# Two weight chunks in one transfer: rows of 8 to 10 KB and a ring allotted by pairs

## What was changed

Chunks 2m and 2m+1 are one transfer. In DRAM the two chunks of a pair lie side by side, so that a partition's row is 2048 or 2560 columns (8 or 10 KB; 2656 in the first block) instead of 1024 or 1536; the weights of the last projection are laid out in the same way. The ring is allotted in pairs, a transfer waits until both chunks below it are free, and 8 semaphores signal landings, one for each pair. Splits and matmuls work chunk by chunk as before, and free them one by one.

```diff
-LANDED = 16
+LANDED = 8
...
-OFFSET = np.cumsum([0] + [P * k.width for k in CHUNKS if k.kind != "out"]).tolist()
+PAIRED = [CHUNKS[c].width + CHUNKS[c + 1].width for c in range(0, N, 2)]
+OUT_AT = START[B_OUT] // 2
+OFFSET = np.cumsum([0] + [P * w for w in PAIRED[:OUT_AT]]).tolist()
...
-RAW_AT, RAW_FREE = ring([k.width for k in CHUNKS], RAW_COLS)
+PAIR_AT, PAIR_FREE = ring(PAIRED, RAW_COLS)
+RAW_AT = [PAIR_AT[c // 2] + (CHUNKS[c - 1].width if c % 2 else 0) for c in range(N)]
...
     def landed(c):
-        return raw_landed[c % LANDED], 16 * (c // LANDED + 1)
+        return raw_landed[c // 2 % LANDED], 16 * (c // 2 // LANDED + 1)
...
-    def source(c):
-        k = CHUNKS[c]
-        if k.kind != "out":
-            return weights[OFFSET[c]:OFFSET[c + 1]].rearrange("(p w) -> p w", p=P)
-        return w_out[k.block - B_OUT, k.kt]
+    def source(m):
+        if m < OUT_AT:
+            return weights[OFFSET[m]:OFFSET[m + 1]].rearrange("(p w) -> p w", p=P)
+        return w_out[m - OUT_AT]
...
-            for c in range(N):
-                if RAW_FREE[c]:
-                    sp.wait_ge(weights_free, RAW_FREE[c])
-                sp.dma_start(raw[:, raw_place(c)], source(c)).then_inc(landed(c)[0], 16)
-                if c % 2 == 0 and c // 2 + 1 < X_PIECES:
-                    load_x(c // 2 + 1)
+            for m in range(N // 2):
+                if PAIR_FREE[m]:
+                    sp.wait_ge(weights_free, 2 * PAIR_FREE[m])
+                sp.dma_start(raw[:, pair_place(m)], source(m)).then_inc(landed(2 * m)[0], 16)
+                if m + 1 < X_PIECES:
+                    load_x(m + 1)
```

More of the change, by code:

```diff
@@ L154 @@
 CMP_AT = next(c for c, k in enumerate(CHUNKS) if k.kind == "compress")
-OFFSET = np.cumsum([0] + [P * k.width for k in CHUNKS if k.kind != "out"]).tolist()
+PAIRED = [CHUNKS[c].width + CHUNKS[c + 1].width for c in range(0, N, 2)]
+OUT_AT = START[B_OUT] // 2
+assert N % 2 == 0 and START[B_OUT] % 2 == 0
+OFFSET = np.cumsum([0] + [P * w for w in PAIRED[:OUT_AT]]).tolist()
 SPLITS = np.cumsum([k.kind != "compress" for k in CHUNKS]).tolist()
@@ L176 @@
 RAW_COLS, HI_COLS = 10240, 6144
-RAW_AT, RAW_FREE = ring([k.width for k in CHUNKS], RAW_COLS)
+PAIR_AT, PAIR_FREE = ring(PAIRED, RAW_COLS)
+RAW_AT = [PAIR_AT[c // 2] + (CHUNKS[c - 1].width if c % 2 else 0) for c in range(N)]
 HI_AT, HI_FREE = ring([k.width if k.kind != "compress" else 0 for k in CHUNKS], HI_COLS)
-assert all(c - free < LANDED for c, free in enumerate(RAW_FREE))
+assert all(m - free < LANDED for m, free in enumerate(PAIR_FREE))
 LEAVE, TURN, USE_ACT, USE_DVE, USE_HI, USE_LO = 3, 4, 7, 8, 9, 10
@@ L363, in landed, with pair_place @@
     def landed(c):
-        return raw_landed[c % LANDED], 16 * (c // LANDED + 1)
-    def source(c):
-        k = CHUNKS[c]
-        if k.kind != "out":
-            return weights[OFFSET[c]:OFFSET[c + 1]].rearrange("(p w) -> p w", p=P)
-        return w_out[k.block - B_OUT, k.kt]
+        return raw_landed[c // 2 % LANDED], 16 * (c // 2 // LANDED + 1)
+    def pair_place(m):
+        return slice(PAIR_AT[m], PAIR_AT[m] + PAIRED[m])
+    def source(m):
+        if m < OUT_AT:
+            return weights[OFFSET[m]:OFFSET[m + 1]].rearrange("(p w) -> p w", p=P)
+        return w_out[m - OUT_AT]
     def tile_range(b, first):
@@ L397, in _ @@
             sp.dma_start(vec[:], small).then_inc(vec_landed, 16)
-            for c in range(N):
-                if RAW_FREE[c]:
-                    sp.wait_ge(weights_free, RAW_FREE[c])
-                sp.dma_start(raw[:, raw_place(c)], source(c)).then_inc(landed(c)[0], 16)
-                if c % 2 == 0 and c // 2 + 1 < X_PIECES:
-                    load_x(c // 2 + 1)
-                if c == 2 * X_PIECES:
+            for m in range(N // 2):
[4 more added lines that the diff above has]
+                    load_x(m + 1)
+                if m == X_PIECES:
                     sp.dma_start(tab[:, 0:C_BAND], table[:, 0:C_BAND]).then_inc(tab_landed, 16)
                     sp.dma_start(tab[0:NEAR, C_BAND:C_END], table[0:NEAR, C_BAND:C_END]).then_inc(band_landed, 16)
-                if c == END[B_LAST_IN] + LANDED:
+                if m == (END[B_LAST_IN] + 16) // 2:
                     sp.wait_ge(weights_free, END[B_LAST_IN] + 1)
@@ L1224, in chunk @@
         return np.concatenate(columns, axis=1)
-    weights = np.concatenate([chunk(k).ravel() for k in CHUNKS if k.kind != "out"])
+    weights = np.concatenate([np.concatenate([chunk(CHUNKS[2 * m]), chunk(CHUNKS[2 * m + 1])], axis=1).ravel()
+                              for m in range(OUT_AT)])
     half_cols = D // HALVES
-    w_outs = [blocks(w_out[:, h * half_cols:(h + 1) * half_cols]) for h in range(HALVES)]
+    w_outs = [np.ascontiguousarray(blocks(w_out[:, h * half_cols:(h + 1) * half_cols])
+                                   .reshape(KT, 2, P, WIDTH).transpose(0, 2, 1, 3)).reshape(KT, P, 2 * WIDTH)
+              for h in range(HALVES)]
     small = np.concatenate([
```

## The program it belongs to

```python
def hybrid_layer(x, ...):
    h = rms_norm(x, norm_g)
    proj = h @ w_in                        # 4096 x 19504
    pool_u, pool_z, q, nsa_z, kc, vc, ks, vs, kw, vw, nsa_g, merge_g = jnp.split(proj, split_points(), axis=-1)
    pool_out = pool_mixer(pool_u, pool_w, pool_scale) * jax.nn.silu(pool_z)
    ...
    o = jax.vmap(nsa_sequence)(q, kc, vc, ks, heads(vs), kw, heads(vw), gates)
    nsa_out = o * jax.nn.silu(nsa_z)
    gm = jax.nn.sigmoid(merge_g.reshape(B, T, N_MERGE, D_MODEL) + merge_bias)
    y = gm[:, :, 0] * (pool_out @ w_pool_up) + gm[:, :, 1] * (nsa_out @ w_nsa_up)
    return x + (y.astype(x.dtype) @ w_out)
```

## Where the time went without the edit

| what | before |
|---|---|
| time, median of 3 | 1383.17 us |
| span of the profiled execution, slowest core | 1366.1 us |
| PE busy | 1175.3 us (86%) |
| DVE busy | 1054.7 us (77%) |
| ACT busy | 897.8 us (66%) |
| DMA, mean over the span | 319 GB/s, 435.43 MB |
| DMA packets, of them under 8 KB | 105860, 105792 |
| chain that ended last | DMA 34%, PE 32%, DVE 18%, ACT 11% |

### Its profile

The page is one execution under the profiler, slowest core; times in us unless marked ns, Lnnn a source line. Parts: engine busy times, 40 slices in busy tenths (PEclk is TensorE's granted clock), DMA queues, the critical chain, the costliest instruction groups (busy, mean ns, idle before and its releaser), DMA issues.

```text
span 1366.1 us, 13825 instructions; the slowest of 8 cores (1348.2 to 1366.1 us)
## 1 busy us (share of the span) xinstructions
PE 1175.3 (86%) x4999; PEld 875.4 (64%) x4999; DVE 1054.7 (77%) x917; ACT 897.8 (66%) x911; POOL 197.2 (14%) x150
## 2 busy tenths in 40 slices
PE   2799889898989899999999898888888888888777
PEld 2577667676768676767667676666656556655544
DVE  6977777777775778777777788777787877788887
ACT  4557667666664666676666676766676766677665
POOL 6500000000000000000000001000077777300000
PEclk9699999999999999999999999999999999899999
DMA  8689999999999999999999999999998988799997
GB/s 289 223 282 333 334 325 337 322 325 333 323 339 323 336 331 314 343 335 317 334 336 335 337 340 319 325 321 318 328 342 301 309 302 287 261 334 334 330 334 258
DMA packets 105860, 435.43 MB, mean 319 GB/s; under 512 B 11760, under 2 KB 12224, under 8 KB 105792
## 3 DMA queue, kind: packets, MB, share of 16 engines
q1 hardware_dynamic: 105792, 434.54, 95.5%
HBM read 433.97 MB, written 0.52 MB: 318 GB/s over the span
## 4 chain that ended last, share of the span: by engine, by line
DMA 34%; PE 32%; DVE 18%; ACT 11%; issue 3%; POOL 2%; ACTq 0%; SPq 0%; DVEq 0%
DMA raw<-weights 29%; PE ps L986 14%; DVE w_lo L675 14%; PE ps L1000 10%; ACT w_hi L493 9%; DMA raw<-w_out 5%; PE ps L973 3%; DVE act L681 2%; PE ps L1022 2%; POOL w_lo L475 1%; PE ps L935 1%; POOL bias L457 1%; PE ps L1158 1%; DMA vec<-small 0%; ACT s L581 0%
## 5 line engine op out<-in xcount | busy, mean ns | idle before, releaser
L675 DVE TENSOR_TENSOR w_lo<-raw,w_hi 128x1024 fp32r<-128x1024 f32 (+4 forms) x711 | 952.8, 1372 | 261.8 <-ACT w_hi L493 257.6
L493 ACT ACTIVATE w_hi<-raw 128x1024 fp32r<-128x1024 f32 (+3 forms) x711 | 814.8, 1172 | 351.6 <-DMA raw<-weights 279.2
L986 PE MATMUL ps<-w_hi,act 128*128 128x512 f32 x896 | 305.7, 423 | 121.2 <-DVE w_lo L675 112.6
L986 PE MATMUL ps<-w_lo,act 128*128 128x512 f32 x896 | 288.5, 404 | 0.0
L986 PEld LDWEIGHTS ps<-w_hi,act 128*128 128x128 f32 x896 | 159.5, 194 | 199.4 <-DVE w_lo L675 156.1
L1000 PE MATMUL ps<-w_hi,act 128*128 128x512 f32 x768 | 250.8, 408 | 0.0
L986 PEld LDWEIGHTS ps<-w_lo,act 128*128 128x128 f32 x896 | 172.8, 193 | 42.0
L1000 PEld LDWEIGHTS ps<-w_hi,act 128*128 128x128 f32 x768 | 154.0, 202 | 32.6
L1000 PE MATMUL ps<-w_lo,act 128*128 128x512 f32 x384 | 156.0, 406 | 0.0
L475 POOL TENSOR_TENSOR w_lo<-raw,w_hi 128x224 fp32r<-128x224 f32 x107 | 123.1, 1171 | 183.9 <-ACT w_hi L493 183.1
L1000 PEld LDWEIGHTS ps<-w_lo,act 128*128 128x128 f32 x384 | 77.5, 202 | 15.8
(11 more groups left out here) (155 smaller groups left out, 718.9 us busy)
## 6 DMA issues: line engine op xcount, KB each, us to landing
raw<-weights SPq DMA_DIRECT2D x445, 512.0 KB, 8.6
raw<-weights SPq DMA_DIRECT2D x179, 768.0 KB, 8.2
raw<-w_out SPq DMA_DIRECT2D x64, 512.0 KB, 11.9
raw<-weights SPq DMA_DIRECT2D x13, 792.0 KB, 7.8
raw<-weights SPq DMA_DIRECT2D x19, 536.0 KB, 8.4
x<-x_t SPq DMA_DIRECT2D x8, 512.0 KB, 10.4
res<-x_res SPq DMA_DIRECT2D x1, 512.0 KB, 7.3
tab<-table SPq DMA_DIRECT2D x1, 332.5 KB, 8.2
```

Of the source, the lines that this page charges most:

```text
L493: a.activation(w_hi[:, hi_place(c)], raw[:, raw_place(c)], ACT.Copy).then_inc(hi_done, 1)
L675: v.tensor_tensor(w_lo[:, raw_cols], raw[:, raw_cols], up(w_hi[:, hi_cols]), ALU.subtract).then_inc(split_done, 1)
L986: m = mm(ps[:, bank + n, :], st, w[:, n * BANK:(n + 1) * BANK], start=(k.first and part == 0), stop=(k.last and part == 1))
```

## On the chip

The edit cost 6.0% of the run time.

The changed kernel takes 1471.81 us (median of 4 runs, 1462.08 to 1483.56) against 1382.86 us before in the same comparison: a ratio of 1.060 with a 95% interval of 1.0553 to 1.0647. It is slower by 6%, and outside the range predicted.

The account below looks back on a forecast made before the run. The prediction took the weight stream's bytes to bound the kernel over most of its length. It summed 1383.2 + 1.7 (first landing) + 1.2 (end) - 1 (fewer transfers) = 1385 us, with a range of 1366 to 1401 us.

Parts of the forecast that it names:

- The kernel is bound by the bytes of its weight stream over most of its length: Outside the start, attention and end: DMA engines busy 0.99 or 1.00 of the time at 330 to 332 GB/s.
- The queue stays filled: Between start and end: waiting for two free slots and two landings costs nothing, as engines need only about 3.4 to 4.6 us.
- the ring's cycle of some 16 us: Late in the kernel: of this cycle the three engines need about 3.4 us, about 4.6 us with a second chunk behind.
- The way to slower: All stages: coarser ring leaves the queue dry where engines stumble, 2% or 26 us, 1409 us; slower by over 1%: chance 0.21.
- The two tolls at the ends: Start: 0.55 MB more before the first split, 1.7 us; end: one more conversion or subtraction after the last landing, 1.2 us.
- At most 1 us for fewer transfers: Whole weight stream: half the transfers and rows twice as long save at most 1 us.
- the prediction's way to faster: All packets: 5 ns fixed cost in each 197 ns, halving saves 17 us, 1366 us; faster by over 1%: chance 0.19.
- The comparison of two stages of before with rows of 4 KB and with mixed rows: 100 to 300 us against 1200 to 1300 us: 330 against 332 GB/s, taken to show no notable fixed cost per row or transfer.

## Afterwards

### Why the prediction was wrong

The main cause of the 6% is that the ring allotted by pairs makes some transfers start too late, and the DMA queue, which bounds the kernel, runs empty. Where wide chunks (1536 columns instead of 1024) ride along, a transfer of before starts with 6 to 8 chunks issued ahead of it still in use (its lead). By pairs the lead is 6, and 4 for 40 of 231 pairs, since pairs of 2560 and 2048 columns do not tile the ring's 10240. With the late starts of these 40 pairs put into the kernel before, and nothing else of the change, it took 1419.2 us against 1369.8 (1.035); with equal slots of 2560 columns in the changed kernel the ratio fell from 1.060 to 1.021. A lead of 6 for all, mostly one chunk less than before, cost only 1.010. The second cause is that the first chunk of a pair waits for the landing of both: put into the kernel before by itself, that cost 1.022.

Point by point:

- "The kernel is bound by the bytes of its weight stream over most of its length" was right, and it is why the loss is not made up: a queue that works 0.99 of the time has no spare time in which to catch up. It worked 0.84 to 0.88 of the time between 100 and 900 us after the change.
- "The queue stays filled" is the step that failed. It held the engines' 3.4 or 4.6 us behind a landing against "the ring's cycle of some 16 us". That cycle was read at 1200 to 1245 us, where all chunks are narrow and a slot is waited for at a lead of 9 chunks. It was carried over to the 800 us in which two chunks of five are wide, without working out what the ring gives there. It also took the rest of the cycle for slack, though the transfer itself belongs to the loop (a median of 8.0 us from issue to landing on the changed kernel's chain of waits between 100 and 900 us). On that chain the starts of one transfer and the next lay at least 13.5 us apart, and about half of them 14 to 19, against 11.4 us worth of chunks at a lead of 4, and 15.2 at a lead of 6. Over the profiled span the queue stood idle for 199 us, where it was 61 before. Near the end the reasoning did hold: the lead of 8 kept the share at 1.00.
- The way to slower (a coarser ring leaves the queue dry where the engines stumble, 2% of its time, 1409 us) named the mechanism but not the place, and 2% was too little. The queue runs dry in the steady stages, by 0.11 to 0.16 of the share. It had to be the forecast, as the leads can be counted from the code.
- The two tolls at the ends, 1.7 us for the first landing and 1.2 us for the last two chunks, came out about as counted. The first conversion starts 1.0 us later (11.59 against 10.60 us) and that of the third chunk 1.7 us later (18.00 against 16.28); from the last landing to the last instruction it takes 7.3 us against 6.0. What was put at nothing is the same wait in between. Waiting for the partner's landing alone took the kernel before from 1378.3 to 1406.8 us (1.022); on top of places by pairs and starts that wait for both slots, it took it from 1426.3 to 1485.8 us.
- "At most 1 us for fewer transfers" was too small as well. With places, starts and landings by pairs but the transfers single and short, the kernel took 1485.8 us (1.079); with the long transfers it is at 1.060, some 26 us better, which is more than the 17 us of the prediction's way to faster. With the queue full (share 1.00) and all chunks narrow, the changed kernel moves 341 GB/s in 100 us, and five such stretches of kernels with short rows have 330 to 337, so 1 to 3% less. Of the 24.8 us between the profiled spans of the two kernels, the queue's work accounts for 9.5 (1271.2 to 1261.7 us) and its idle time for 15.3 (213.9 to 198.6). Why one long transfer leaves the queue idle for less than two short ones do stays open. The comparison of two stages of before with rows of 4 KB and with mixed rows (332 and 330 GB/s) could not see this: they differ in more than their rows, and no row there is as long as 8 KB.

The Trainium skill, "DMA: Bandwidth & Descriptors", section "Rules for kernel authors", advises 128 partitions and at least 1 MiB a DMA for most bandwidth. The runs agree in direction: the same ring with transfers of 1 MB and more was 1.9 points better than with 0.5 to 0.8 MB. By that rule alone the change would have been a gain; here the ring that the larger transfer asked for cost four times as much.

The parts of the loss, as ratios to the kernel before: with places by pairs and starts that wait for both slots it is 1.037, and the 40 late pairs alone give 1.035; with landings by pairs too it is 1.079; with the long transfers 1.060. With equal slots 1.021 is left. Some of it is the first block, where 6 pairs still have a lead of 4: in the first 100 us that kernel moves 241 GB/s against 263 before, 2.2 MB less, or about 7 us at 330 GB/s (an estimate). The rest was not taken apart.

### What to carry to other kernels

Before a transfer is made larger in a ring of fixed size, count for every transfer which piece must be free before it starts, and look at the smallest of these leads rather than at the mean: one late pair in six cost 3.5%, a mean lead lower still but even cost 1%. Hold that lead, times the time of a piece, against the whole loop from a freed slot over transfer, landing and use to the next free slot, in each stage by itself. Where sizes in a ring differ, equal slots with some columns unused can be faster than a tight fit.

### What was not expected of the hardware

The busy share of the queue overstates what gaps cost. From the kernel before to the changed one the share falls from 95.5% to 86.4%, by 9.5% of itself, but the rate over the span only from 319 to 298 GB/s, by 6.6%. While the queue is busy it moves 344 GB/s (434.52 MB in 0.864 x 1460.3 us) against 333 before (434.54 MB in 0.955 x 1366.1 us). Most of that is not due to the long rows: with everything by pairs but short transfers it is 342, with the 40 late pairs alone 340, while the kernel with a lead of 6 throughout, which has no more idle time than before, stays at 330. Why a queue with gaps is faster between them isn't shown. Single slices of 2.5 us over 400 GB/s are no sign of it, as the kernel before has them too (409 and 415 between 600 and 700 us).

Half as many packets of twice the length moved the same bytes at 341 GB/s with the queue full, against 330 to 337 with short rows.
